# Hybrid attention and retention layer on eight cores: other order and other queue for DMAs where the attention starts, one ScalarE step moved at the end

## The chip, the cores and the metric

The kernel runs as one program on the 8 cores of one Trainium2 chip. Each core has TensorE (PE, matrix products), VectorE (DVE), ScalarE (ACT), GpSimd (POOL) and SyncE (SP), which here only issues DMAs. The cores don't exchange data: six of them work on the long sequence and two on the short one, each for its own 768 tokens and for the context that these need. The metric is the time of one launch on the device, that of the slowest core, in microseconds (us).

## The reference

Two requests, of 1024 and 4096 tokens, with a model width of 1024, go through one layer with shared weights. Half of the heads do a 2-D neighbourhood attention, half a retention in both directions:

```python
def encoder_layer(x, c, norm_gain, w_ada, b_ada, w_in, na_q_gain, na_k_gain, na_rpb,
                  ret_decay_f, ret_decay_b, ret_out_gain, w_out):
    mod = jax.nn.silu(c) @ w_ada + b_ada
    shift, scale, gate = jnp.split(mod, 3, axis=-1)
    h = rms_norm(x, norm_gain) * (1 + scale[:, None]) + shift[:, None]
    proj = h @ w_in
    ...
    qa = rms_norm(to_heads(qa, NA_HEADS), na_q_gain) * (NA_HEAD_DIM ** -0.5)
    ka = rms_norm(to_heads(ka, NA_HEADS), na_k_gain)
    na = neighborhood_attention(qa, ka, to_heads(va, NA_HEADS), na_rpb)
    na = na.transpose(0, 2, 1, 3).reshape(B, T, NA_WIDTH) * jax.nn.silu(ga)
    ...
    fwd = retention_chunkwise(qr, kr, vr, lg_f, strict=False)
    bwd = flip(retention_chunkwise(flip(qr), flip(kr), flip(vr), lg_b, strict=True))
    ret = rms_norm((fwd + bwd).transpose(0, 2, 1, 3), ret_out_gain).reshape(B, T, RET_WIDTH) * jax.nn.silu(gr)
    mix = jnp.concatenate([na, ret], axis=-1) @ w_out
    return x + gate[:, None] * mix
```

The attention works on a grid of rows of 64 tokens; a query sees a window of 8 rows and 16 columns, with a relative bias. The retention goes over chunks of 128 tokens.

## The kernel before

**Tiles and visits.** Tokens are worked on in tiles of 128. A core goes through 54 visits `w`: in each a tile `x` is projected on two blocks of 512 columns of `w_in` (`project(w, 0)` and `project(w, 1)` on PE, 24 matmuls each, because each factor is split into a high and a low part and three products are summed). Visits 0 to 9 and 26 to 47 ("A") make keys and values of the retention; 10 to 19 ("B") keys and values of the attention; 20 to 25 ("C") its queries and gates; 48 to 53 ("D") queries and gates of the retention. `A2` is 26, `D0` 48. For a tile, ScalarE makes the high part (`high`, x_hi), GpSimd the low one (`low`, x_lo), and DVE takes a projection out of its bank (`affine`, y) and rotates it (`rotate`, rope_products and k_rot).

**The attention's steps.** In visits 27 to 47 the attention runs between the projections: 48 steps `s` (a unit of tokens, a pair of heads). A step needs two DMAs of queries (`load_queries`, q_step), values (`load_values`, v_step), a bias table (`load_table`), and every second step keys (`load_kT`). In a visit there are 8 phases; a step is spread over several of them: `score(2s)`, `score(2s+1)` on PE (bank<-kT,q_step); GpSimd has put table and mask together before that (`mask_table`, biased<-table,row_mask); DVE adds and takes the minimum (`add_bias`, biased<-bank,biased, with neg_max); ScalarE exponentiates (`exponentiate`, probs<-biased); PE turns the result (`turn_probs`, bank<-ident,probs); DVE and ScalarE take a half each (`take_probs`, probs_T<-bank); PE multiplies with the values (`value`).

**What sets the order.** Everything is written out by hand: each engine runs its list in order, and waits on semaphores stand in the list. All DMAs but ten small ones at the start are issued by SP, one after the other; a wait in this list holds back all that stands behind it. The loop over `w` on SP asks `slots_in(w)` for the steps `t` whose loads belong into the visit: 0 and 1 in visit 26, 2 in 27, 3 and 4 in 28, 5 in 29. `load_table(2)` waits until GpSimd has used the first table buffer (`table_masked`), `load_queries(s)` until the scores of two steps ago are done (`scored`).

**Places that the change touches.** `store_heads(v)` writes the normed queries of a tile (head_parts) to the scratch tensor q_d, with 8 DMAs; the last, `store_heads(25)`, stands in SP's list of visit 26. head_parts lies where k_dec of the retention lies: `decay_keys(26)` on ScalarE waits for these stores. `store_y1(25)` writes the last gate tile (ag_d). `load_gate_half` reads gates back (ag_in, 4 DMAs each); they are used from visit 31 on. In the D visits SP issues per tile `load_parts(m)`: na_d, part_d and rg_d into mix, part_in and rg_in; then come `o_square(m)` (ACT, squared<-part_in), `o_mean` (DVE), `o_power` (POOL), `o_mix` (DVE, mix<-part_in,o_stat,rg_in), `turn_mix` (PE, bank<-ident,mix), `o_high` (ACT, m_hi), `o_low` (DVE, m_lo) and `project_out` (PE, bank<-w_hi,m_hi). `load_w_out(1)` is one DMA of 2048 KB, whose rows `w_out_high(8)` to `(15)` on ScalarE and `w_out_low` on DVE split. `begin_part(n)` waits until the previous part is stored.

## Time and profile before

| | us |
|---|---|
| median of 3 runs | 870.59 |
| the 3 runs | 869.89, 870.59, 871.08 |
| the profiled execution | 870.71 |
| its span on the slowest core, core 7 | 868.6 |
| spans of the eight cores | 859.0 to 868.6 |

On core 7 the engines are busy for PE 827.5 us (95% of the span), weight load 681.9 (79%), DVE 534.0 (61%), ACT 316.1 (36%) and POOL 258.7 (30%). The time of a launch is its span and about 2.1 us around it (870.71 less 868.6). The matmuls overlap in the records: a busy PE of 95% means that the other 5% are gaps, each of which has a name in the view of the waits.

### The profile page before, as it was taken

The numbers are of one execution on the slowest core, as the hardware profiler recorded it, in microseconds if no ns is written. First come the engines' busy times: TensorE is split into PE (matmuls) and PEld (weight loads), VectorE is DVE, ScalarE is ACT, GpSimd is POOL, SyncE is SP. The second block draws the span as 40 slices with busy tenths as digits, with TensorE's granted clock in tenths as the row PEclk, the third lists the DMA queues.
The fourth block names the chain that finished last, engine by engine and source line by source line (L and its number), as shares of the span: only waits on it lengthen the run. The fifth ranks groups of instructions, "written<-read, shape, count | busy, mean of one in ns | idle before, by whom it ended". The sixth has DMA issues, their size and how long they took to land.

```text
span 868.6 us, 12310 instructions; the slowest of 8 cores (859.0 to 868.6 us)
## 1 busy us (share of the span) xinstructions
PE 827.5 (95%) x4268; PEld 681.9 (79%) x4268; DVE 534.0 (61%) x981; ACT 316.1 (36%) x636; POOL 258.7 (30%) x179
## 2 busy tenths in 40 slices
PE   0799999999999999999999999999999999999998
PEld 0677888788888788778888888888788888888786
DVE  5896678558876487534446545544577936675742
ACT  0623433334432445334443543433245442423210
POOL 1231312245443233523444354433121131311000
PEclk9999999999999999999999999999999999999999
DMA  8961974369865776799887798762184454457432
GB/s 248 333 230 38 269 222 116 116 188 294 234 168 150 209 217 185 209 268 249 237 254 226 223 274 245 214 194 88 43 295 158 143 211 162 155 176 244 146 102 74
DMA packets 104532, 169.46 MB, mean 195 GB/s; under 512 B 30423, under 2 KB 65239, under 8 KB 100887
## 3 DMA queue, kind: packets, MB, share of 16 engines
q1 hardware_dynamic: 103184, 168.60, 64.1%
q8 instruction: 34, 0.56, 0.3%
q10 hardware_dynamic: 1287, 0.08, 0.1%
q14 instruction: 27, 0.22, 0.1%
HBM read 140.28 MB, written 32.29 MB: 199 GB/s over the span
## 4 chain that ended last, share of the span: by engine, by line
PE 81%; DMA 7%; DVE 5%; SPq 2%; ACT 2%; issue 2%; POOL 1%; DVEq 0%; POOLq 0%; ACTq 0%
PE bank L1646 59%; PE bank L1811 6%; PE bank L1652 3%; PE bank L1768 3%; DMA ada<-in_ada 3%; DMA xT<-in_xT 2%; PE bank L1744 2%; PE bank L1756 2%; DVE bias L1205 2%; DMA rg_in<-rg_d 1%; DMA q_step<-q_d 1%; DMA table<-table_d 1%; SPq L490 1%; PE bank L1688 1%; PE bank L1629 1%
## 5 line engine op out<-in xcount | busy, mean ns | idle before, releaser
L1646 PE MATMUL bank<-w_hi,x_hi 128*128 128x512 f32 x864 | 354.5, 410 | 5.4 <-DVE w_lo L1189 5.0
L1646 PE MATMUL bank<-w_hi,x_lo 128*128 128x512 f32 x864 | 339.8, 393 | 0.0
L1646 PE MATMUL bank<-w_lo,x_hi 128*128 128x512 f32 x864 | 339.7, 393 | 0.0
L794 POOL TENSOR_TENSOR x_lo<-xT,x_hi 128x1024 fp32r<-128x1024 f32 x54 | 129.8, 2403 | 262.9 <-ACT x_hi L888 262.9
L1646 PEld LDWEIGHTS bank<-w_hi,x_hi 128*128 128x128 f32 x864 | 164.2, 190 | 41.9 <-issue 5.2
L1646 PEld LDWEIGHTS bank<-w_hi,x_lo 128*128 128x128 f32 x864 | 163.5, 189 | 36.1
L1646 PEld LDWEIGHTS bank<-w_lo,x_hi 128*128 128x128 f32 x864 | 164.1, 190 | 32.1 <-issue 2.2
L1262 DVE SCALAR_TENSOR_TENSOR y<-bank,x_rstd,bias 128x512 f32<-128x512 f32 x96 | 71.3, 744 | 28.1 <-PE bank L1646 22.1
L888 ACT ACTIVATE x_hi<-xT 128x1024 fp32r<-128x1024 f32 x54 | 57.0, 1055 | 55.0 <-DMA xT<-in_xT 33.3
L995 ACT ACTIVATE probs<-biased,neg_max 128x480 f32<-128x480 f32 x48 | 33.3, 695 | 102.6 <-DVE neg_max L1396 102.5
L816 POOL TENSOR_TENSOR biased<-table,row_mask 128x480 f32<-128x480 f32 x48 | 50.1, 1053 | 69.1 <-ACT probs L995 43.2
L1396 DVE CUSTOM_DVE_ANT_0 biased<-bank,biased 128x480 f32<-128x480 f32 x48 | 31.4, 655 | 53.1 <-PE bank L1744 53.0
L1325 DVE TENSOR_TENSOR normed<-y,stat 128x512 f32<-128x512 f32 x16 | 46.0, 2877 | 24.8 <-POOL stat L805 24.8
L805 POOL TENSOR_TENSOR stat<-stat,minus_half 128x8 f32<-128x8 f32 x16 | 29.1, 1818 | 100.2 <-DVE stat L1320 100.2
L923 ACT ACTIVATE k_dec<-k_rot,expo 128x128 f32<-128x128 f32 x104 | 33.1, 390 | 69.6 <-DVE k_rot L1286 64.2
L1189 DVE SCALAR_TENSOR_TENSOR w_lo<-w_raw,mod,w_hi 128x512 fp32r<-128x512 f32 x64 | 54.4, 875 | 5.2 <-ACT w_hi L905 2.4
L1403 DVE COPY probs_T<-bank 120x512 f32<-120x512 f32 x24 | 16.6, 690 | 48.9 <-PE bank L1756 48.9
L905 ACT ACTIVATE w_hi<-w_raw,mod 128x512 fp32r<-128x512 f32 x64 | 41.3, 709 | 0.0
L1811 PE MATMUL bank<-w_hi,m_hi 128*128 128x512 f32 x96 | 38.6, 402 | 0.9 <-DVE m_lo L1460 0.9
L1811 PE MATMUL bank<-w_hi,m_lo 128*128 128x512 f32 x96 | 37.6, 392 | 0.0
L1811 PE MATMUL bank<-w_lo,m_hi 128*128 128x512 f32 x96 | 37.6, 392 | 0.0
L800 POOL TENSOR_TENSOR x_rstd<-x_sum,minus_half 128x1 f32<-128x1 f32 x32 | 24.7, 772 | 42.0 <-DVE x_sum L1226 37.1
(141 smaller groups left out, 950.7 us busy)
## 6 DMA issues: line engine op xcount, KB each, us to landing
xT<-in_xT SPq DMA_DIRECT2D x54, 512.0 KB, 4.9
x_tok<-in_x SPq DMA_DIRECT2D x32, 512.0 KB, 7.4
w_raw<-in_w_in SPq DMA_DIRECT2D x16, 1024.0 KB, 8.2
table<-table_d SPq DMA_DIRECT2D x24, 480.0 KB, 7.7
kT<-kT_d SPq DMA_DIRECT2D x12, 768.0 KB, 7.0
ada<-in_ada SPq DMA_DIRECT2D x6, 1024.0 KB, 21.1
q_step<-q_d SPq DMA_DIRECT2D x48, 128.0 KB, 5.8
v_step<-v_d SPq DMA_DIRECT2D x24, 240.0 KB, 5.6
```

What stands on the lines that cost most here:

```text
L794: nc.gpsimd.tensor_tensor(x_lo[:, v % 2], xT[:, v % 2], x_hi[:, v % 2].bitcast(F32), ALU.subtract).then_inc(lo_made, 1)
L816: nc.gpsimd.tensor_tensor(rows(biased[j % 4][:]), rows(table[s % 2][:, h]), row_mask[:, step(s)[0]].unsqueeze(2).to_broadcast([P, KR, KC]) ...
L888: nc.scalar.activation(x_hi[:, v % 2], xT[:, v % 2], ACT.Copy).then_inc(hi_made, 1)
L905: nc.scalar.activation(w_hi[b % 4][:, k], raw[:, k], ACT.Copy, scale=mod[:, 0, k:k + 1]).then_inc(w_hi_made, 1)
L923: last = nc.scalar.activation(k_dec[:, v % 2, head(h)], k_rot[:, v % 2, head(h)], ACT.Copy, scale=decay_w[:, h, r:r + 1])
L995: nc.scalar.activation(probs[:, j % 4], biased[j % 4][:], ACT.Exp, scale=-1.0, bias=neg_max[:, j % 4:j % 4 + 1], accum_out=sums[:, j // 2 ...
L1189: V.scalar_tensor_tensor(out=w_lo[b % 4][:, k], in0=raw[:, k], scalar=mod[:, 0, k:k + 1], in1=w_hi[b % 4][:, k].bitcast(F32), op0=ALU.mult ...
L1262: V.scalar_tensor_tensor(out=(y1 if n else y0)[:, v % 2], in0=proj_bank(v, n)[:], scalar=x_rstd[:, slot(v):slot(v) + 1], in1=bias_buffer(b ...
L1325: V.tensor_tensor(heads8(normed[:]), heads8(y0[:, v % 2]), stat[:, 2].unsqueeze(2).to_broadcast([P, NH, NHD]), ALU.mult).then_inc(h_normed, 1)
L1396: V.tensor_tensor_reduce(out=biased[j % 4][:], in0=score_bank[j % 2][:, 0:KEYS], in1=biased[j % 4][:], scale=1.0, scalar=3.0e38, op0=ALU.a ...
L1646: last = T.matmul(to, x[:, par, k], wt[b % 4][:, k], start=(k == 0 and j == 0), stop=(k == KB - 1 and j == 2))
L1811: last = T.matmul(bank[2 + f % 2][:], x[mix_buffer(m)][:, k], wt[out_place[n]][:, k], start=(k == 0 and j == 0), stop=(k == KB - 1 and j = ...
```

## The change

Nothing is computed otherwise; DMAs and one ScalarE operation stand at other places. In visit 26 SP now issues the first keys and queries ahead of the first table, and for step 1 queries, values and the gate store ahead of the third table and the second keys. `store_heads(25)` leaves SP: ScalarE issues its 8 DMAs in visit 27, behind `high(28)` and ahead of the first `exponentiate`. The first two `load_gate_half` move from step 2 to step 5. At the end `load_w_out(1)` moves behind `load_parts(3)`, and in ScalarE's list `o_high(2)` stands ahead of `o_square(3)`.

```diff
+        def store_heads_by(eng, v):
+            n = v - B0
+            eng.wait_ge(h_lo_made, n + 1)
+            for odd in range(2):
...
@@ sync, loop over w
                     if t == 0:
-                        load_table(0)
                         load_kT(0)
                         load_queries(0)
-                    if t == 2:
+                        load_table(0)
+                    if t == 5:
                         load_gate_half(0)
                         load_gate_half(1)
+                    if t == 1:
+                        load_queries(1)
+                        load_values(0)
+                        store_y1(A2 - 1)
                     if t + 1 < STEPS:
                         load_table(t + 1)
                     if t % 2 and (t + 1) // 2 < STEPS // KINDS:
                         load_kT((t + 1) // 2)
-                    if 0 < t < STEPS:
+                    if 1 < t < STEPS:
                         load_queries(t)
-                    if 0 <= t - 1 < STEPS:
+                    if 0 < t - 1 < STEPS:
                         load_values(t - 1)
@@
-                    load_w_out(1)
...
-                if v >= 0 and (group(v) == "B" or own(v) >= 0):
+                if v >= 0 and (group(v) == "B" or own(v) >= 0) and w != A2:
...
-                if w == A2:
-                    store_heads(A2 - 1)
@@
                     load_parts(n - 3)
+                if n == OWN:
+                    load_w_out(1)
@@ scalar
+                if w == A2 + 1:
+                    store_heads_by(act, A2 - 1)
@@
             take_turned(OWN - 1)
+            o_high(2)
             o_square(3)
-            o_high(2)
             begin_part(OWN - 1)
```

First place: SP's list in visit 26, from which PE's first scores are fed (table, keys kT, queries q_step, values v_step, gate store ag_d, stores of the query heads q_d), before:

```order
L594 DMA table_111<-table_d 128x960 [waits table_stored,projected]
L585 DMA kT_109<-kT_d 128x2x768 [waits heads_stored1,heads_stored0,projected]
L563 DMA q_step_113<-q_d 64x2x256 [waits heads_stored1,heads_stored0,projected]
L563 DMA q_step_113<-q_d 64x2x256
L594 DMA table_112<-table_d 128x960
L594 DMA table_111<-table_d 128x960 [waits table_masked]
L585 DMA kT_110<-kT_d 128x2x768
L563 DMA q_step_114<-q_d 64x2x256 x2
L575 DMA v_step_115<-v_d 120x4x128 [waits y1_stored1,y1_stored0]
L474 DMA ag_d<-y_95 128x512 [waits silu_done]
L490 DMA q_d<-head_parts 64x4x64 [waits h_lo_made]
```

and now:

```order
L588 DMA kT_109<-kT_d 128x2x768 [waits heads_stored1,heads_stored0,projected]
L566 DMA q_step_113<-q_d 64x2x256 [waits heads_stored1,heads_stored0,projected]
L566 DMA q_step_113<-q_d 64x2x256
L597 DMA table_111<-table_d 128x960 [waits table_stored,projected]
L597 DMA table_112<-table_d 128x960
L566 DMA q_step_114<-q_d 64x2x256 x2
L578 DMA v_step_115<-v_d 120x4x128 [waits y1_stored1,y1_stored0]
L492 DMA ag_d<-y_95 128x512 [waits silu_done]
L597 DMA table_111<-table_d 128x960 [waits table_masked]
L588 DMA kT_110<-kT_d 128x2x768
```

The keys and queries of step 0 now lead, the values and queries of step 1 stand ahead of the table that waits on `table_masked`, and q_d is gone.

Second place: SP's list in visit 27 up to the queries of step 2, for the scores that PE waits for a second time, before:

```order
L490 DMA q_d<-head_parts 64x4x64 x7
L405 DMA xT<-in_xT 128x1024 [waits lo_made]
L409 DMA x_tok<-in_x 128x1024 [waits x_squared]
L414 DMA trig<-in_trig 128x192 [waits multiplied]
L608 DMA ag_in_127<-ag_d 32x512 [waits y1_stored1,y1_stored0,projected]
L608 DMA ag_in_127<-ag_d 32x512 x3
L608 DMA ag_in_128<-ag_d 32x512 x4
L594 DMA table_112<-table_d 128x960 [waits table_masked]
L563 DMA q_step_113<-q_d 64x2x256 [waits scored]
```

and now:

```order
L423 DMA xT<-in_xT 128x1024 [waits lo_made]
L427 DMA x_tok<-in_x 128x1024 [waits x_squared]
L432 DMA trig<-in_trig 128x192 [waits multiplied]
L597 DMA table_112<-table_d 128x960 [waits table_masked]
L566 DMA q_step_113<-q_d 64x2x256 [waits scored]
```

The last 7 of the q_d stores and the 8 loads ag_in no longer stand ahead of these queries.

Third place: ScalarE's list in visit 27, before its first exponentiate, before:

```order
L888 ACTIVATE x_hi<-xT 128x1024 [waits projected,xT_in0]
L995 ACT_TABLE_LOAD
L995 ACTIVATE probs,sums<-biased_117,neg_max 128x480 [waits biased_made]
L893 ACTIVATE x_tok,x_sum<-x_tok 128x1024 [waits x_tok_in0]
L995 ACTIVATE probs,sums<-biased_118,neg_max 128x480 [waits biased_made]
L923 ACTIVATE k_dec<-k_rot,expo 128x128 [waits heads_stored1,kv_done,heads_stored0,rotated]
L923 ACTIVATE k_dec<-k_rot,expo 128x128 x3
L923 ACTIVATE k_dec<-k_rot,expo 128x128 [waits kv_done,rotated]
L923 ACTIVATE k_dec<-k_rot,expo 128x128 x3
```

and now:

```order
L894 ACTIVATE x_hi<-xT 128x1024 [waits projected,xT_in0]
L411 DMA q_d<-head_parts 64x4x64 [waits h_lo_made]
L411 DMA q_d<-head_parts 64x4x64 x7
L1001 ACT_TABLE_LOAD
L1001 ACTIVATE probs,sums<-biased_117,neg_max 128x480 [waits biased_made]
L899 ACTIVATE x_tok,x_sum<-x_tok 128x1024 [waits x_tok_in0]
L1001 ACTIVATE probs,sums<-biased_118,neg_max 128x480 [waits biased_made]
L929 ACTIVATE k_dec<-k_rot,expo 128x128 [waits heads_stored1,kv_done,heads_stored0,rotated]
L929 ACTIVATE k_dec<-k_rot,expo 128x128 x3
```

The 8 stores stand behind x_hi of tile 28 and ahead of the table load and of all that ScalarE does for the attention.

## Rows read from the trace of the kernel before

**Rows 1.** Page, first line: span of core 7, and of all cores.

```profile
span 868.6 us, 12310 instructions; the slowest of 8 cores (859.0 to 868.6 us)
```

**Rows 2.** Waits of PE, core 7: who was waited for, us in total, times, longest.

```profile
PE bank L1744 <- DMA q_step<-q_d: 4.0, 2, 2.1
...
PE bank L1796 <- DVE mix L1453: 1.4, 1, 1.4
...
PE bank L1811 <- DVE m_lo L1460: 0.9, 1, 0.9
```

**Rows 3.** Timeline of PE, core 7: start us, us, line, tiles, count [idle before <-releaser].

```profile
361.12 1.13 PE L1744 MATMUL bank<-kT,q_step 128*128 128x480 f32 x2 [1.91 <-DMA q_step<-q_d]
...
369.22 0.60 PE L1756 MATMUL bank<-ident,probs 128*120 128x128 f32 x4
...
372.88 0.60 PE L1756 MATMUL bank<-ident,probs 128*120 128x128 f32 x4
...
385.17 1.17 PE L1744 MATMUL bank<-kT,q_step 128*128 128x480 f32 x2 [2.14 <-DMA q_step<-q_d]
...
388.62 0.60 PE L1756 MATMUL bank<-ident,probs 128*120 128x128 f32 x4
```

**Rows 4.** Timeline of PE, core 0, same place as rows 3.

```profile
362.66 0.71 PE L1744 MATMUL bank<-kT,q_step 128*128 128x480 f32 x2 [3.60 <-DMA q_step<-q_d]
...
369.14 0.60 PE L1756 MATMUL bank<-ident,probs 128*120 128x128 f32 x4
```

**Rows 5.** Windows of core 7: us, PE busy (x), the others, PEclk, DMA share, GB/s.

```profile
359.00:365.00 6.00, 4.09 (x11) 3.15 (x11) 3.81 (x6) 3.12 (x6) 4.53 (x6) 0.72 0.59 165
```

**Rows 6.** Timeline of SP, core 7, where the attention starts: start, us of issue.

```profile
352.57 2.32 SPq L563 DMA_DIRECT2D q_step<-q_d  x2
...
364.47 6.92 SPq L490 DMA_DIRECT2D q_d<-head_parts  x8
...
377.60 1.24 SPq L563 DMA_DIRECT2D q_step<-q_d  x2
```

**Rows 7.** Timeline of ACT, core 7, first exponentiate.

```profile
357.95 1.06 ACT L888 ACTIVATE x_hi<-xT 128x1024 fp32r<-128x1024 f32 x1 [1.99 <-PE bank L1646]
...
362.99 0.69 ACT L995 ACTIVATE probs<-biased,neg_max 128x480 f32<-128x480 f32 x1 [2.68 <-DVE neg_max L1396]
```

**Rows 8.** Timeline of ACT, core 7, at the start: its own DMA issues, and a table load.

```profile
2.91 0.21 ACT L878 ACTIVATE silu_c<-cond 128x8 f32<-128x8 f32 x1 [0.23 <-DMA cond<-in_c]
2.92 0.36 ACTq L880 DMA_DIRECT2D norm_gain<-in_norm_gain  x1
...
7.52 0.73 ACTq L883 DMA_DIRECT2D lg<-in_decays  x1
...
40.20 1.28 ACT L1046 ACT_TABLE_LOAD   x1
...
41.50 0.21 ACT L1046 ACTIVATE lg<-lg 128x8 f32<-128x8 f32 x1
```

**Rows 9.** Timeline of DVE, core 7: affine and rotate of tile 26, then those of 27.

```profile
357.03 0.74 DVE L1262 SCALAR_TENSOR_TENSOR y<-bank,x_rstd,bias 128x512 f32<-128x512 f32 x1
...
361.29 0.74 DVE L1262 SCALAR_TENSOR_TENSOR y<-bank,x_rstd,bias 128x512 f32<-128x512 f32 x1
...
364.85 0.15 DVE L1226 TENSOR_SCALAR x_sum<-x_sum 128x1 f32<-128x1 f32 x1 [1.89 <-ACT x_tok L893]
...
368.04 0.75 DVE L1262 SCALAR_TENSOR_TENSOR y<-bank,x_rstd,bias 128x512 f32<-128x512 f32 x1 [0.72 <-PE bank L1646]
...
371.13 0.68 DVE L1403 COPY probs_T<-bank 120x512 f32<-120x512 f32 x1
```

**Rows 10.** Core 7: DMA issues of 785 to 790 us (KB, us to landing), SP, ACT.

```profile
w_raw<-in_w_out SPq DMA_DIRECT2D x1, 2048.0 KB, 12.1
...
786.35 0.43 SPq L636 DMA_DIRECT2D w_raw<-in_w_out  x1
...
803.62 2.22 ACT L1022 ACTIVATE w_hi<-w_raw 128x512 fp32r<-128x512 f32 x4
```

More of the change, by code:

```diff
@@ L395, in mix_buffer @@
             return m % 4
+        def store_heads_by(eng, v):
+            n = v - B0
+            eng.wait_ge(h_lo_made, n + 1)
+            for odd in range(2):
+                rows = slice(odd * NHD, (odd + 1) * NHD)
+                for p in range(2):
+                    src = head_parts[rows, n % 2, p].bitcast(F32)
+                    if group(v) == "B":
+                        eng.dma_start(kT_d.rearrange("d (j x) t -> d j x t", x=2)
+                                      [p * NHD:(p + 1) * NHD, :, odd, n * P:(n + 1) * P], src
+                                      ).then_inc(heads_stored[n % 2], 16)
+                    else:
+                        i, half = own(v) // 2, own(v) % 2
+                        for k in range(KINDS):
+                            eng.dma_start(q_d[p, :, i * KINDS + k].rearrange("d (j x) t -> d j x t", x=2)
+                                          [:, :, odd, half * W:(half + 1) * W], src[:, :, k * W:(k + 1) * W]
+                                          ).then_inc(heads_stored[n % 2], 16)
         block = ctx.enter_context(nc.Block())
@@ L476, in store_heads @@
             def store_heads(v):
-                n = v - B0
-                sp.wait_ge(h_lo_made, n + 1)
-                for odd in range(2):
-                    rows = slice(odd * NHD, (odd + 1) * NHD)
-                    for p in range(2):
-                        src = head_parts[rows, n % 2, p].bitcast(F32)
-                        if group(v) == "B":
-                            sp.dma_start(kT_d.rearrange("d (j x) t -> d j x t", x=2)
-                                         [p * NHD:(p + 1) * NHD, :, odd, n * P:(n + 1) * P], src
-                                         ).then_inc(heads_stored[n % 2], 16)
-                        else:
-                            i, half = own(v) // 2, own(v) % 2
-                            for k in range(KINDS):
-                                sp.dma_start(q_d[p, :, i * KINDS + k].rearrange("d (j x) t -> d j x t", x=2)
-                                             [:, :, odd, half * W:(half + 1) * W], src[:, :, k * W:(k + 1) * W]
-                                             ).then_inc(heads_stored[n % 2], 16)
+                store_heads_by(sp, v)
             def load_block(b, half):
```

## The prediction

> **What bounds the kernel now.** I read the page first: PE is busy for 95% of the span, and the slowest of the cores ends at 868.6 us [rows 1]. So the time moves only where PE stands still. Next the waits of PE: apart from the first 60 us, which the change doesn't touch, three kinds lie where it acts: 4.0 us in two waits for queries, 1.4 us for DVE's mix and 0.9 us for DVE's low part [rows 2]. Then PE's timeline around them. The first score ought to start at 361.12 - 1.91 = 359.21 and starts at 361.12; the score of step 2 waits for 2.14 us, to 385.17 [rows 3]. Both waits cost more than their length: from score(0) to the first turn_probs core 7 needs 369.22 - 361.12 = 8.10 us, and core 0, with the same list, 369.14 - 362.66 = 6.48 us [rows 3, 4]. The granted clock says why: 0.72 between 359 and 365 us, which is a mixture of the 1.2 and the 2.4 GHz level, after PE had stood still [rows 5]. Core 0 stood still longer (3.60 us) and kept the upper level, so the low level follows such a wait on some cores only.
>
> Last SP's timeline. The queries of step 0 are issued at 352.57 behind a table; those of step 2 only at 377.60, because SP spends 6.92 us from 364.47 on the eight stores q_d, and eight loads ag_in follow [rows 6]. SP is a queue of issues here, and its order decides what lands late.
>
> **The sum, part by part,** on core 7 of the profiled execution.
>
> *First queries.* With keys and queries ahead of the table, 480 KB less travel ahead of them and they are issued about 0.5 us earlier. The wait is 1.91 us, and the low clock behind it cost 8.10 - 6.48 = 1.62 us: 3.53 us can go. Even if the queries come 1 us late it costs nothing extra, as the next paragraph but one shows. The first table lands later in exchange; ScalarE used what comes of it at 362.99 [rows 7], and will not be ready for it before 364.6 (below), which hides 1.6 us of that; what is beyond is within the bounds below.
>
> *Queries of step 2.* Without q_d and ag_in ahead of them they are issued about 11 us earlier (6.92 us, and eight issues of ag_in at about 0.5), near 367 and some 13 us ahead of their score. The wait of 2.14 us goes. Behind it, two phases took 372.88 - 369.22 = 3.66 us at the upper clock, so one takes 1.83, but this one took 388.62 - 385.17 = 3.45: 1.62 us more [rows 3]. Together 3.76 us. The loads ag_in go to visit 29, where SP waits for scores anyway, and are used two visits later: nothing.
>
> *The eight stores on ScalarE.* This is the price. ScalarE hands over x_hi of tile 28 at 357.95 [rows 7]. Its own DMA issues may begin while an activation runs: one started at 2.92, an operation at 2.91 [rows 8]. Eight of them, at the start of the program, took from 2.92 to 7.52 + 0.73 = 8.25, that is 5.33 us [rows 8]. So they end at 363.3, and with a table load of 1.28 us [rows 8] the first exponentiate starts at 364.6 where it started at 362.99 [rows 7]. PE wants its result for turn_probs(0) at 359.21 + 6.48 = 365.7; it ends at 365.3. That just fits. What doesn't fit is the longer loop: DVE's second add_bias stands behind a small x_sum operation, which waits for ScalarE's x_tok, which stands behind exponentiate(0). x_sum came 364.85 - 362.99 = 1.86 us behind the start of the exponentiate [rows 7, 9]: now at 366.5. Add 0.15 and 0.74 us: the add_bias ends at 367.35. Then come affine and rotate of tile 27 ahead of the copy probs_T. They took 371.13 - 368.04 = 3.09 us here and 361.29 - 357.03 = 4.26 us for tile 26 [rows 9]; I take the middle, 3.7, because GpSimd is busy beside both. With the copy's 0.68 us probs_T is there at 371.7. PE wants it for turn_probs(1) at 365.7 + 3.66 = 369.35. **New wait: 2.4 us.** Bounds: with 3.09 it is 1.75; with issues as slow as SP's (6.92 us for the eight [rows 6]) and 4.26 it is 4.5, and 5.5 if the issues can't start beside x_hi. Should the low clock follow it too, 1.6 us come on top. If ScalarE's queue took the stores at no cost the new wait would be nothing. Since this wait is counted from 359.21, queries up to 2 us late disappear in it.
>
> *What the stores free.* decay_keys(26) waits for them. They are issued by 363.3, not by 371.4, and ScalarE comes to it at about 368. The cover is 3 us; if it were gone, key_values(26) on PE would wait.
>
> The Trainium skill ("DMA: Bandwidth & Descriptors", section "Issuing engines are not separate DMA queues") says that DMAs issued from several engines share the same 16 DMA engines, and that a second issuer saves issue time alone. Here, [rows 5] show a DMA share of 0.59 and [rows 6] 6.92 us of issue time, so issue time is what this stage lacks; by the rule and by the rows the gain is the same.
>
> *The end.* The waits of 0.93 and 1.40 us, 2.33 in all [rows 2], come from parts 3 landing late beside the 2048 KB of w_out, and from o_high(2) standing behind o_square(3). With w_out issued behind the parts and the two swapped, both go. The price: w_out took 12.1 us to land from 786.35, and ScalarE first used it at 803.62 [rows 10]. Issued at 793.1 it lands at 805.2, 1.6 us after that. ScalarE then splits four rows (2.22 us), DVE three, then weigh(5), finish(1) and o_low(3), on which PE's fourth output block waits. Before, DVE was through with o_low(3) about 1 us ahead of PE, and its list had 2 us of work there that can now be done earlier; but PE comes 2.33 us sooner. I take a new wait of 0.3 us, with 0 and 2.3 (all the gain lost) as bounds.
>
> Sum: 868.6 - 3.53 - 3.76 - 2.33 = 859.0; + 2.4 + 0.3 = 861.7 for the span; with the 2.1 us around it **863.8 us**. The median of the runs (870.59) lies 0.1 below the profiled execution (870.71), so no correction. Core 7 may not be the slowest then: the shortest span is 859.0 us [rows 1], the same as core 7 without its waits, so the eight should come close to one another.
>
> **The rivals.**
> 1. *Forecast:* a wait of 1.7 to 3.5 us at turn_probs(1), clock kept: 863.1 to 864.9. Chance 0.45.
> 2. *The new wait brings the low clock,* as two of two did on core 7, but not that on core 0: 863.8 + 1.6 = 865.4, up to 867 with slower issues. 0.20.
> 3. *The loop through ScalarE is shorter* than its rows say, as issues overlap more: the wait is 0 to 1.7 us: 861.1 to 863.1. 0.15.
> 4. *w_out becomes the bound at the end:* it lands 2 us later than 805.2, o_low(3) is late, and the 2.33 us come back: about 866. For it: SP's next large loads; against: the same bytes in all. 0.06.
> 5. *The table load costs more when the next operation is ready.* In the rows of this case nothing follows a load but the next operation (40.20 + 1.28 = 41.48, next at 41.50 [rows 8]); if something of its length did, exponentiate(0) would end 1.3 us later, and both turns with it: 865.1. 0.04. The Trainium skill ("ScalarE: Activation LUTs", section "What ACT_TABLE_LOAD costs") adds a drain of about 1.38 us to each switch; by it the estimate would be 865.2, and the trace so far speaks against it.
> 6. *The order isn't the cause,* the DMA engines are: the queries still land late. Then only the end gains: 868.4. Against it, the share of 0.59 in the window of the first wait [rows 5]. 0.05.
> 7. *Slower than before:* the eight issues clog ScalarE. Two q_step issues took SP 2.32 us [rows 6], 1.16 each. The kernel is slower once the wait and its low clock exceed 11 us, that is from 1.5 us an issue; at 1.6 it is 873. 0.05.
>
> **How the numbers follow.** The range from 861.5 to 868.5 takes cases 1 to 6 without the best part of 3 and the worst of 2, some 0.85. A measurement of this kernel can tell about 0.2% (1.7 us) from no change. Faster by more than that (below 868.9): cases 1 to 5 and most of 6, 0.92. Within it: 0.04, from 6 and 7. Slower (above 872.3): 0.04.
>
> **What would show it.** In the profile of the changed kernel: no wait of L1744's scores for q_step above 1.5 us on any core (if not, case 6). PE's bank<-ident,probs waits for DVE's probs_T by 1.7 to 3.5 us, once; no such wait means case 3. Eight ACTq issues of q_d from about 358 in 5.3 us; 9 us or more is case 7. The first probs starts 1.28 us behind the last issue, or later in case 5. PEclk in the window behind the wait: below 0.9 is case 2. At the end PE's waits for mix and m_lo are gone, w_out lands around 805, and w_hi follows it at once; a new wait for m_lo above 1 us is case 4. The forecast is wrong if PE waits at a place that isn't named here, or if visit 28 and after show new waits for tables or keys.

## The result, and the profile after

The changed kernel takes **868.75 us** (median of 12 runs, 866.78 to 933.61), the kernel before on the same chip 870.83 us (12 runs). The ratio is 0.9977, with a 95% interval from 0.9967 to 0.9988: 2.0 us faster, by an interval that excludes no change. The forecast was 863.8 us, and the time lies above the range's upper end of 868.5. A second comparison on another chip gave 0.9975 (0.996 to 0.999). (Some executions run with one die or both at a lower granted clock, whatever the kernel: ratios leave them out, and mean spans of cores are taken from dies at full clock only.)

The profiled execution took 868.49 us. Its page has, for [rows 1]:

```profile
span 866.4 us, 12310 instructions; the slowest of 8 cores (861.9 to 866.4 us)
```

PE's waits on its slowest core, core 0, which answer to [rows 2]:

```profile
PE bank L1764 <- DVE probs_T L1411: 2.4, 1, 2.4
PE bank L1737 <- DVE weighted L1367: 2.3, 1, 2.3
...
PE bank L1752 <- DMA q_step<-q_d: 0.5, 1, 0.5
```

The waits for mix and for m_lo are gone, on every core. That for queries is down to 0.5 us. Two new ones stand in their place: 2.4 us for probs_T and 2.3 us for weighted. PE's timeline at the first of them, for [rows 3, 4]:

```profile
360.24 0.71 PE L1752 MATMUL bank<-kT,q_step 128*128 128x480 f32 x2 [0.54 <-DMA q_step<-q_d]
...
366.87 0.65 PE L1764 MATMUL bank<-ident,probs 128*120 128x128 f32 x4
...
373.10 0.62 PE L1764 MATMUL bank<-ident,probs 128*120 128x128 f32 x4 [2.37 <-DVE probs_T L1411]
```

Score(0) was due at 359.70, its start less its wait (call this time S), and came 0.54 us late. Turn_probs(1) stood still for 2.37 us. What it stood for is read backwards, on VectorE, for [rows 9]:

```profile
364.82 0.66 DVE L1404 CUSTOM_DVE_ANT_0 biased<-bank,biased 128x480 f32<-128x480 f32 x1 [3.77 <-POOL biased L822]
...
367.89 0.15 DVE L1234 TENSOR_SCALAR x_sum<-x_sum 128x1 f32<-128x1 f32 x1 [2.41 <-ACT x_tok L899]
368.01 0.66 DVE L1404 CUSTOM_DVE_ANT_0 biased<-bank,biased 128x480 f32<-128x480 f32 x1
...
368.60 0.75 DVE L1270 SCALAR_TENSOR_TENSOR y<-bank,x_rstd,bias 128x512 f32<-128x512 f32 x1
...
372.27 0.68 DVE L1411 COPY probs_T<-bank 120x512 f32<-120x512 f32 x1
```

and on ScalarE, for [rows 7, 8]:

```profile
358.44 1.06 ACT L894 ACTIVATE x_hi<-xT 128x1024 fp32r<-128x1024 f32 x1 [2.00 <-PE bank L1654]
358.46 6.24 ACTq L411 DMA_DIRECT2D q_d<-head_parts  x8
364.74 1.28 ACT L1001 ACT_TABLE_LOAD   x1 [5.24 <-issue]
366.03 0.70 ACT L1001 ACTIVATE probs<-biased,neg_max 128x480 f32<-128x480 f32 x1
...
366.72 1.04 ACT L899 ACTIVATE x_tok<-x_tok 128x1024 f32<-128x1024 f32 x1
...
368.71 0.70 ACT L1001 ACTIVATE probs<-biased,neg_max 128x480 f32<-128x480 f32 x1 [0.85 <-DVE neg_max L1404]
```

The eight q_d issues begin beside x_hi, as forecast, and take 6.24 us. The table load stands directly behind them, exponentiate(0) behind that, then x_tok (366.72), x_sum (367.89), the second add_bias (368.01), affine and rotate (368.60 to 372.27), and probs_T. But VectorE's first add_bias was late too: at 364.82 it had waited 3.77 us for GpSimd's masked table, and GpSimd for the table itself:

```profile
363.68 3.85 POOL L822 TENSOR_TENSOR biased<-table,row_mask 128x480 f32<-128x480 f32 x4 [11.12 <-DMA table<-table_d]
```

Table(0), asked for behind the queries now, landed at 363.7. The first score's result was there at 361. The add_bias ended at 365.48, though, still ahead of the end of ScalarE's table load (366.02), and the exponentiate followed the load at once.

At the end, first SP's issues (for the SP row in [rows 10]), then ScalarE, VectorE and PE, all of core 0:

```profile
789.67 0.43 SPq L639 DMA_DIRECT2D w_raw<-in_w_out  x1
790.14 0.43 SPq L634 DMA_DIRECT2D part_d<-part  x1
```

```profile
w_raw<-in_w_out SPq DMA_DIRECT2D x1, 2048.0 KB, 12.3
...
part_d<-part SPq DMA_DIRECT2D x1, 256.0 KB, 12.5
```

```profile
794.17 0.63 ACT L1033 ACTIVATE squared<-part_in 128x512 f32<-128x512 f32 x1
802.74 1.14 ACT L994 ACTIVATE part<-bank,expo 128x128 f32<-128x128 f32 x4 [7.93 <-DMA part_d<-part]
803.75 2.20 ACT L1028 ACTIVATE w_hi<-w_raw 128x512 fp32r<-128x512 f32 x4
```

```profile
804.43 1.90 DVE L1444 TENSOR_TENSOR w_lo<-w_raw,w_hi 128x512 fp32r<-128x512 f32 x3 [5.96 <-ACT w_hi L1028]
806.24 0.68 DVE L1367 TENSOR_TENSOR weighted<-bank,within 128x512 f32<-128x512 f32 x1
```

```profile
804.34 0.39 PE L1819 MATMUL bank<-w_hi,m_lo 128*128 128x512 f32 x1
806.98 1.16 PE L1737 MATMUL bank<-rv_odd,weighted 128*128 128x128 f32 x8 [2.25 <-DVE weighted L1367]
807.89 0.61 PE L1819 MATMUL bank<-w_hi,m_hi 128*128 128x512 f32 x1
808.30 0.63 PE L1819 MATMUL bank<-w_lo,m_hi 128*128 128x512 f32 x1
```

The store of part(4) is issued right behind the 2048 KB of w_out. It lands 12.5 us later, begin_part(5) on ScalarE stands 7.93 us for it, and w_hi, w_lo, weighted and PE's intra(5) stand behind begin_part in this order. Behind PE's wait the matmuls come 0.43 us apart instead of 0.23, up to 811.6: the granted clock between 806 and 813 us is 0.76 on this core, a mixture of 1.2 and 2.4 GHz, which costs 1.8 us more (nine matmuls, 0.20 us each).

**All eight cores.** The time is that of the slowest of eight, so I add up, for each core of a profiled execution, PE's waits in the stages that the change touches. The column probs_T has both waits of turn_probs: for VectorE's probs_T and for ScalarE's exponentiate (probs), the latter 0.3 us at most in the profile after. Means over the cores, in us, and the span from S to the end:

| profiled execution | queries | probs_T | end (mix, m_lo or weighted) | from S to the end (standard deviation) |
|---|---|---|---|---|
| before | 3.5 (1.5 to 5.2) | 0.0 | 1.4 (0 to 2.4) | 505.6 (2.8) |
| after | 0.9 (0.3 to 2.4) | 2.1 (0 to 3.4) | 1.6 (0.9 to 2.3) | 505.4 (1.2) |

What is left of the last column without the waits is 500.7 and 500.8 us; 499.6 is the least of the sixteen cores, and what I looked up of the rest is low clock. So on the mean core the change exchanges 4.9 us of waits for 4.6. Over all comparisons, the span of a core at full clock is **864.05 us before (340 core spans, standard deviation 3.1) and 864.02 us after (184, standard deviation 1.6)**. The mean core didn't move. What moved is the spread, and with it the slowest of eight: where all cores were at full clock the slowest stood 4.1 us above the mean core before (31 executions) and 2.3 us after (19).

### The profile page after: what moved, and what is told of

Same layout as the page of the kernel before. It is cut to its first block, busy times and chain, and to the rows that moved or that the text cites. A ratio compares the mean times of both kernels' runs of the same rounds, so it can differ in the third digit from the quotient of the medians.

```text
span 866.4 us, 12310 instructions; the slowest of 8 cores (861.9 to 866.4 us)
## 1 busy us (share of the span) xinstructions
PE 824.3 (95%) x4268; PEld 680.2 (79%) x4268; DVE 533.5 (62%) x981; ACT 316.1 (36%) x636; POOL 258.6 (30%) x179
## 4 chain that ended last, share of the span: by engine, by line
PE 84%; DMA 5%; DVE 4%; ACT 2%; issue 2%; SPq 1%; ACTq 1%; POOL 0%; DVEq 0%; POOLq 0%
PE bank L1654 62%; PE bank L1819 6%; PE bank L1660 3%; PE bank L1776 3%; DMA xT<-in_xT 3%; PE bank L1764 2%; PE bank L1752 2%; DVE bias L1213 2%; DMA part_d<-part 1%; DMA q_step<-q_d 1%; PE bank L1696 1%; PE bank L1637 1%; ACT k_dec L929 1%; ACTq L411 1%; PE bank L1737 1%
```

## The experiments

Line numbers shift by a few between kernels; names don't. The first four were compared on one chip.

**e1, the start alone.** The end is as before:

```diff
                     load_residual(1)
+                    load_w_out(1)
...
-                if n == OWN:
-                    load_w_out(1)
...
-            o_high(2)
             o_square(3)
+            o_high(2)
```

> The changed kernel with the end as in the kernel before: the second half of w_out is asked for ahead of the last tiles' loads again, and o_square(3) stands ahead of o_high(2) on ScalarE. Theory A (the start pays about what was forecast, and the end gives its gain back): first and second query waits gone (3.53 + 3.76 us with their low clock), in their place PE's wait for probs_T of 2.4 us and about 0.9 us in smaller pieces, on some cores 1.6 us of low clock: 2.4 to 4.0 us faster than the kernel before, that is 866.8 to 868.4 us, about 867.6, and the waits for mix and m_lo (1.4 + 0.9 us) are back at the end. Rival B (the start is what fell short, since the low clock follows the new wait wherever it is; the end brought its 2.0 us): within 0.5 us of the kernel before, 870.3 to 871.3 us.

Measured: 1.0003 (0.9976 to 1.0029) of the kernel before; mean core 864.3 us (92 core spans, deviation 1.9). PE's waits on the mean core: queries 0.9, probs_T 1.9, end 1.9. So the time fell where rival B put it, but not for B's reason: the end shows no gain either (e2). Theory A's 2.4 to 4.0 us of gain are refuted. I had still counted them on the slowest core. The cores are nearly as even as in the changed kernel, so its slowest core should have gained too. The time doesn't show it: the interval is 2.3 us to either side, wide through one run of 875.5 us, and leaves that open.

**e2, the end alone.** The kernel before with the diff of e1 turned round.

> The kernel before with only the end of the change: the second half of w_out behind the loads of mix(3), o_high(2) ahead of o_square(3). Theory A: the waits for mix and m_lo go (2.33 us), and in their place PE waits 0.9 to 2.3 us for weighted (intra(5)), with up to 1.75 us of low clock behind it: between 1.4 us faster and 1.7 us slower than the kernel before, about the same (870.5 us). Rival B: the end alone is worth 2.0 to 2.3 us, 868.5 us; then no wait of over 1 us for weighted shows on the slowest core.

Measured: mix and m_lo gone, weighted 0.8 us on the mean core (0.2 to 1.2), queries as before (3.3; up to 5.7). The mean core took 864.0 us (24 core spans). Only two of its times can be compared (868.9, 869.6), too few for a ratio; the kernel before had 863.8 on this chip (160 core spans). Theory A's end holds by the mean core, no gain worth 2 us, with a smaller new wait than in the whole change.

**e3, part(4)'s store ahead of w_out.**

```diff
                 if n == OWN:
+                    store_part(OWN - 2)
                     load_w_out(1)
...
-                if n > 1:
+                if 1 < n < OWN:
                     store_part(n - 2)
```

> The changed kernel with one line more: the store of part(4) to part_d is issued ahead of the 2048 KB load of w_out instead of behind it. Theory A (the store lands with w_out because it is queued behind it, and begin_part(5) stands for it on ScalarE): begin_part(5) starts by 798.5 us on core 0 instead of 802.74, then w_hi of block 8 waits for w_out itself, which lands some 12.3 us behind its own issue at about 790.3, so near 802.6: it starts 1.1 us earlier than 803.75, and so does weigh(5): PE's wait for weighted 1.1 us instead of 2.25. About 1 us faster than the changed kernel (867.7 us), 0 to 2.8 us with the low clock. Rival C (w_out's own landing gates this, part_d only shares it): w_hi starts 0.4 us later or at the same time, and the time is that of the changed kernel (868.7) or 0.5 us above.

Measured: 0.9969 (0.9954 to 0.9985) of the kernel before; mean core 862.65 us (64 core spans), 1.1 below the kernel before on this chip, and 1.4 below the changed kernel, which ran on others. The profile, ScalarE of core 0, and the store:

```profile
795.50 1.14 ACT L995 ACTIVATE part<-bank,expo 128x128 f32<-128x128 f32 x4 [2.92 <-PE bank L1727]
799.44 2.19 ACT L1029 ACTIVATE w_hi<-w_raw 128x512 fp32r<-128x512 f32 x4 [2.81 <-DMA w_raw<-in_w_out]
```

```profile
part_d<-part SPq DMA_DIRECT2D x1, 256.0 KB, 4.2
```

begin_part(5) waits for PE now, not for the store. w_hi then waits for w_out itself, which lands 11.3 us behind its issue (788.11 to 799.4); in the changed kernel w_hi started 14.1 us behind it. PE's wait for weighted is 0.2 us on the mean core. Theory A holds, with at least the gain expected; rival C is refuted. The Trainium skill ("DMA: Bandwidth & Descriptors", section "Queues, rings and completion order") says that each DMA engine takes a queue's descriptors in the order of its ring. The two kernels agree: the same 256 KB land 12.5 us behind their issue when they stand behind w_out, and 4.2 us when they stand ahead of it.

**e4, weigh(5) ahead of w_out_low.**

```diff
+            weigh(OWN - 1)
             for p in range(8, 11):
                 w_out_low(p)
-            weigh(OWN - 1)
             finish(1)
```

> The changed kernel with weigh(5) ahead of w_out_low(8..10) on VectorE: nothing of it needs w_out. Theory A: PE's wait for weighted (0.9 to 2.3 us) is gone on every core, and with it the low clock behind it on core 0; but m_lo(3) still needs m_hi(3), which stands behind w_hi(8..11) on ScalarE and ends at 806.9 on core 0, so m_lo(3) is there at about 808.3 to 808.9, and the seventh half tile of output wants it at 807.0: a new wait of 1.3 to 1.9 us for m_lo. 0.4 to 2.5 us faster than the changed kernel, about 867.7 us. Rival D (the wait for weighted costs nothing at the end, since the last stores or the kernel's tail set it): the same time as the changed kernel within 0.3 us.

Measured: 0.998 (0.9964 to 0.9995) of the kernel before, mean core 863.5 us (76 core spans), 0.3 below the kernel before on this chip, 0.6 below the changed kernel on others. The wait for weighted is gone on all cores. In its place stands, as expected, one for m_lo(3), 0 to 1.3 us, 0.5 on the mean core; on core 5:

```profile
PE bank L1819 <- DVE m_lo L1468: 1.3, 1, 1.3
```

So a third of the 1.6 us came back at the next thing behind ScalarE's queue. Rival D isn't refuted by this run: the mean core of one and the same kernel, the one before, lay at 863.8 on one chip and 864.4 on another, so 0.6 us is no clear difference. e10 below refutes it: beside the changed kernel on one chip it has no wait at the end (1.3 us less), 0.6 us less at the start, and is 2.3 us shorter.

**e5 to e8** have no times that can be compared, for the reason in brackets at the top. Their profiles still count: from 2 us ahead of S to 13 us behind it PE's granted clock was 1.00 on the cores of e5, e7 and e8 (0.97 in one place, on core 5 of e7), though on many of these cores S itself lies at 375 to 380 us and not near 359. So waits can be read core by core.

> The changed kernel itself, on the chip of the three kernels that follow, to compare them with and to see the change again beside the kernel before. The first four comparisons gave a mean span of the undisturbed cores of 864.0 us for the changed kernel and 863.8 for the kernel before (standard deviations 1.6 and 3.1). Theory F (the change takes the late queries' chance away and with it the spread between cores, and leaves the mean core where it was): mean span within 0.5 us of the kernel before, standard deviation of the spans 1.6 us against 3, time of the slowest core 0.5 to 2 us below. Rival: the mean core is 2 us faster too, as it should be if the gain of the slowest core were the kernel's.

e5 (the changed kernel): queries 0.3, probs_T 2.8 us on the mean core. Theory F had only 4 core spans here; it is settled by e11.

**e6, the end rebuilt.**

```diff
             begin_part(OWN - 1)
-            for p in range(8, 12):
-                w_out_high(p)
             o_high(3)
-            for p in range(12, 16):
+            for p in range(8, 16):
                 w_out_high(p)
...
+            weigh(OWN - 1)
+            finish(1)
+            cross_part(OWN - 1)
+            o_low(3)
             for p in range(8, 11):
                 w_out_low(p)
-            weigh(OWN - 1)
-            finish(1)
-            o_low(3)
-            cross_part(OWN - 1)
+            finish_part(OWN - 1)
             for p in range(11, 14):
                 w_out_low(p)
-            finish_part(OWN - 1)
             finish(2)
```

with the store of part(4) first, as in e3.

> The changed kernel with another order at its end: the store of part(4) ahead of the load of w_out on SP; o_high(3) ahead of w_out_high(8..11) on ScalarE; on VectorE weigh(5), finish(1), cross_part(5) and o_low(3) ahead of w_out_low(8..), nothing of which w_out is needed for. Theory A: PE waits neither for weighted (0.9 to 2.3 us in the changed kernel, mean of the eight cores 1.6) nor for m_lo or for mix between 795 and 815 us; the blocks of w_lo are there by 810, wanted from 812.5. Mean span of a core 1.6 to 2.0 us below the changed kernel's, about 862.2; time 866.5 to 867.3 us. Rival D (a later wait takes it back: the last stores or the loads of part(5) set the end): mean span as with part(4)'s store first alone (862.65) or above.

Measured: on none of the eight cores does PE wait at the end any more, for weighted, m_lo or mix. The time is left to e9 and e10, which contain it.

**e7, mean_x behind rotate.**

```diff
-                        if e == 1 and w + 1 in STAT_OF:
+                        if e == 1 and w + 1 in STAT_OF and w != A2 + 1:
                             mean_x(STAT_OF[w + 1])
...
                             rotate(w)
+                            if w == A2 + 1 and w + 1 in STAT_OF:
+                                mean_x(STAT_OF[w + 1])
```

> The changed kernel with VectorE's mean_x of visit 27 (x_sum) behind add_bias(1), affine and rotate instead of ahead of add_bias(1). Theory G (the new wait for probs_T is a chain through x_tok: exponentiate(0), x_tok, x_sum, add_bias(1), affine and rotate, probs_T): add_bias(1) starts right behind add_bias(0), affine when its bank is there (some 1.6 us earlier), so probs_T comes 1.6 us earlier: the mean of the eight cores' waits falls from 2.1 to 0.5 us; mean span 1.5 us below the changed kernel's. Rival H (the transfers of table(0) set it): probs_T is as late as it was. A third way, less likely: x_lo of the next visit stands behind x_rstd on GpSimd, and PE waits for it at the next project.

Measured: probs_T 1.8 us on the mean core against e5's 2.8 (0.4 to 3.0). The chain through x_tok is real, and worth 1 us of this wait, of the 1.5 forecast. But on cores 3, 4 and 6 PE then waited 3.5, 3.4 and 0.6 us for k_dec, 0.9 us on the mean core, which e5 didn't (more on it in the next section). What holds VectorE next is on core 1:

```profile
382.97 0.75 DVE L1270 SCALAR_TENSOR_TENSOR y<-bank,x_rstd,bias 128x512 f32<-128x512 f32 x1 [2.16 <-POOL x_rstd L806]
```

affine(27) needs x_rstd, and on GpSimd that stands behind the masks of the late table(0). Rival H has that part right.

**e8, the stores on SP, in the stretch in which SP waits.**

```diff
                         store_y1(A2 - 1)
+                        store_heads(A2 - 1)
...
-                if w == A2 + 1:
-                    store_heads_by(act, A2 - 1)
```

> The changed kernel with the last query heads stored by SP again, in the stretch in which SP waits there (between the store of y1 and the load of table(2), 359.5 to 365.6 us on core 0), ScalarE issuing none. Theory I (ScalarE's eight issues, 6.2 us, hold the table load and exponentiate(0) up): exponentiate(0) starts when biased is there: by core (0 to 7) 0.5, 2.1, 0.9, 2.4, 1.3, 2.1, 2.1 and 1.5 us earlier, mean 1.6; PE's mean wait for probs_T 2.1 to 0.5 us; mean span 1.5 us below the changed kernel's. Rival H (biased waits for table(0) in any case): 0.5 us on every core and a mean span within 0.4 us of the changed kernel's. Rival J: SP's eight issues push table(2), kT and xT behind them and PE waits there instead, span as before or longer.

Measured: probs_T 1.3 us, queries 0.8 (e5: 2.8 and 0.3). ScalarE on core 2:

```profile
359.58 1.28 ACT L1002 ACT_TABLE_LOAD   x1
363.04 0.70 ACT L1002 ACTIVATE probs<-biased,neg_max 128x480 f32<-128x480 f32 x1 [2.18 <-DVE neg_max L1403]
```

The table load comes right behind x_hi, and exponentiate(0) now waits for VectorE. So the issues on ScalarE did cost (theory I), by about 1.5 us in probs_T. A third of it returns as late queries of step 2, which SP asks for behind its eight stores (rival J in small).

**e9 and e10, all three corrections, and without e7's.**

> The changed kernel with three corrections together: its end rebuilt (as in e6), the last query heads stored by SP behind the store of y1 (as in e8), and mean_x of visit 27 behind rotate (as in e7). Counted by core from the first score's due time S to the end of the span, with 499.6 us for a core that waits for nothing and runs at full clock. Expected: no wait at the end (changed kernel 1.6 us on the mean core), probs_T and q_step together 1 us (changed kernel 3.0): 500.6 us and less than 1 us of low clock, 501.2 on the mean core against 505.4 for the changed kernel. Mean span about 860.5 us, time of the slowest core 864 to 865 us. Rival K (the two corrections of the start don't add, since affine(27) then waits for x_rstd, which stands behind the masks of table(0) and table(1) on GpSimd): q_step and probs_T together still 2 us, 502.3 on the mean core, time 866.

> The same without moving mean_x: end rebuilt and heads stored by SP. Expected: no wait at the end, q_step and probs_T together 2.1 us as in e8 (mean of its eight cores): 501.7 us plus under 1 us of low clock, 502.3 on the mean core, 3 us below the changed kernel; time 865.5 to 866.5 us. If it equals e9, moving mean_x is worth nothing beside the stores; if e9 is 1 us below, the way through x_tok still counted.

| kernel | waits: queries, probs_T, end | mean core (core spans, deviation) | slowest core, median | ratio to before (95%) |
|---|---|---|---|---|
| before | 3.5, 0.0, 1.4 | 864.4 (108, 3.1) | 870.2 | 1 |
| e11, changed | 0.3, 2.8, 1.3 | 864.1 (84, 1.5) | 868.2 | 0.9975 (0.996 to 0.999) |
| e9 | 1.6, 1.6, 0.0 | 861.5 (56, 1.9) | 866.2 | 0.9947 (0.9928 to 0.9965) |
| e10 | 0.8, 1.7, 0.0 | 861.7 (40, 1.5) | 865.8 | 0.9941 (0.992 to 0.9962) |

(The waits of before are those of its first profile; the rest was compared on one chip.) Rival K holds: moving mean_x gives nothing beside the stores. Both kernels beat the changed one on the mean core, by 2.6 us (e9, where 3.5 were expected) and 2.3 us (e10).

**e11, the changed kernel beside them.**

> The changed kernel beside the two above and the kernel before. Theory F: its mean undisturbed core is within 0.5 us of that of the kernel before, with about half the standard deviation (1.6 against 3.1 us), and its slowest core 0.5 to 2 us below. Rival: the mean core is 2 us faster, as the slowest is.

Theory F holds: mean core 864.1 against 864.4 us, half the deviation, slowest core 2.0 us lower. The rival, that the mean core gains 2 us, is refuted by standard errors of 0.2 and 0.3 us.

**e12, x_rstd ahead of the masks** (e9 and this):

```diff
+                if w == A2:
+                    x_power(STAT_OF[w + 1])
                 for t in slots_in(w):
                     if t < STEPS:
                         mask_table(2 * t)
                         mask_table(2 * t + 1)
-                if w + 1 in STAT_OF:
+                if w + 1 in STAT_OF and w != A2:
                     x_power(STAT_OF[w + 1])
```

> e9 with x_rstd of tile 27 ahead of the four masks of table(0) and table(1) on GpSimd instead of behind them; its x_sum is there at 354 us. Theory L (in e9 affine(27) waited for x_rstd, which ended at 367.95 on core 0, 7.25 us behind S; table(0), asked for behind the queries, held it): affine(27) starts when PE has filled its bank, 6.3 to 6.8 us behind S, and probs_T comes 0.7 to 1.2 us earlier: the mean of q_step and probs_T together 2.2 us (3.2 in e9); from S to the end 502.3 on the mean core (503.35 in e9); time 865 to 866 us. Rival: the bank is no earlier than x_rstd was, and the time is that of e9 and e10 (865.7 to 866.2) within 0.3 us.

Measured: 0.9923 (0.99 to 0.9946) of the kernel before, mean core 860.2 us (40 core spans, standard error 0.4), slowest core 865.4 (median of three). It is the lowest ratio of these kernels, and its interval lies below that of the changed one (0.996 to 0.999). With those of e9 and e10 it overlaps, and it ran on another chip. On core 6, where S was 359.42:

```profile
365.29 0.75 DVE L1270 SCALAR_TENSOR_TENSOR y<-bank,x_rstd,bias 128x512 f32<-128x512 f32 x1
...
366.96 2.62 DVE L1291 TENSOR_TENSOR rope_products<-y,trig 128x256 f32<-128x256 f32 x1
```

affine(27) starts 5.9 us behind S; in the changed kernel it was 8.9 (core 0), in e9 about 7.5. Theory L holds for the start of affine, but probs_T came only 0.5 us earlier on the mean core (1.15 against 1.6 us), because rotate took longer (last section).

**e13, table(0) first again** (e10 and this):

```diff
+                        load_table(0)
                         load_kT(0)
                         load_queries(0)
-                        load_table(0)
```

> e10 with table(0) asked for ahead of kT(0) and the first queries again, as in the kernel before. Theory M (the order of those first loads is a trade between two waits of about the same size: whatever is asked for first lands first): PE's waits for q_step go back up to 2.5 to 3.5 us on the mean core, with low clock behind those over 3 us, those for probs_T fall to 0 to 0.3; the spread between cores grows to a standard deviation of over 2 us; mean span 861.5 to 863.5 us (861.7 in e10), time 867 to 869 us. Rival N (queries first was the whole gain, the late table costs nothing): q_step 3.5 us and probs_T as in e10 (1.8), mean span 864. Rival O (the queries are late because of the stores, not of the table): q_step as in e10 (1.0), probs_T 0: mean span 860.5, time 864.5.

Measured: 0.9954 (0.9936 to 0.9972) of the kernel before; mean core 861.2 us (40 core spans, standard error 0.45), deviation 2.8; slowest core 867.3. Queries 2.1 us on the mean core (0.6 to 3.7), probs_T 0.2. On core 4:

```profile
PE bank L1750 <- DMA q_step<-q_d: 3.7, 1, 3.7
```

```profile
357.55 2.38 POOL L824 TENSOR_TENSOR biased<-table,row_mask 128x480 f32<-128x480 f32 x2 [6.03 <-DMA table<-table_d]
```

The table is there at 357.5, 6 us earlier than on core 0 of the changed kernel, and the queries are late. That is theory M: by the mean core the two orders are the same within their errors (861.2, and 861.7 in e10), but table first has twice the deviation and 1.5 us more on the slowest core. (The two ran on different chips; beside the kernel before they stand at 0.9954 and 0.9941, and those intervals overlap. The kernel before had deviations of 3.1 and 3.2 us there.) Queries first is not less waiting. It is waiting that leaves the cores more even.

## Why the prediction was wrong

*What bounds the kernel: the step that failed first.* The prediction took the 4.0 us of query waits of core 7, their low clock, and its end waits, 9.6 us in all, off that core's 868.6, and wrote that the others would come close to it. Core 7 was the slowest of that execution because these waits and their low clock had hit it hardest: 509.4 us from its S to its end, 502.2 on the core hit least. The mean core had 4.9 us of such waits. Spans of 859.0 to 868.6 in the header [rows 1] were a sample of chance, not a slow core and seven fast ones: which core is slowest changed from run to run. The mean core gains what the mean waits lose, and the kernel gains besides what the spread loses. In 340 core spans the deviation of 3.1 us makes the slowest of eight, drawn at random, 4.0 us worse than the mean; with 1.6 it is 2.2. The difference, 1.7 us, is nearly all of the 2.0 measured. Why the late queries hit some cores harder than others is open (last section).

*First queries, 3.53 us; queries of step 2, 3.76 us.* The mechanisms were right. The second wait was gone on every core of the changed kernel's profile. The first fell to 0.3 to 1.5 us on seven cores and stayed at 2.4 on core 2, above the 1.5 that was named as a bound. The sizes were core 7's.

*The DMA share.* The prediction leaned twice on the share of 0.59 [rows 5]: for "issue time is what this stage lacks", and against case 6. But that window runs from 359 to 365 us, and core 7's first queries had come by 361.12. While they travelled, core 7 of the kernel before shows

```profile
355.00:358.00 3.00, 3.00 (x15) 2.44 (x14) 1.98 (x6) 0.89 (x3) 0.00 (x0) 1.00 0.97 323
```

and the share of these three us is 0.93 to 1.03 on seven of the eight cores. So the DMA engines were nearly full there, and asking earlier need not mean landing in time: core 2 of the changed kernel still waits 2.4 us.

*The late table.* Priced at nothing within the wait X, since "ScalarE will not be ready before 364.6". In the first profile that was so on all eight cores: everywhere the first exponentiate starts within 0.02 us of the end of the table load. But the late table stands right behind. With the stores off ScalarE the exponentiate waits for VectorE (e8), and affine(27) waits for x_rstd, which stands behind the table's masks (e7); the prediction saw neither. e10 and e13 show the price there: what the queries gain on the mean core the table takes back.

*Eight stores on ScalarE, X = 2.4 us.* Their start beside x_hi is as forecast, their length 6.24 us on core 0 (5.5 to 6.9 over the cores) instead of 5.33. The chain to probs_T was named link by link, and affine to probs_T took 3.67 us where 3.7 was put. The waits for probs_T were 2.1 us on the mean core of the first profile (0 to 3.4 by core) and 2.8 in the next two: the term was about right. e8 shows the stores' part in it and e7 that of x_tok. Case 5 is refuted: 364.74 and 1.28 us make 366.02, and the exponentiate, whose input had been there since 365.5, started at 366.03. The Trainium skill ("ScalarE: Activation LUTs", section "What ACT_TABLE_LOAD costs") adds a drain to each switch; here no drain follows the load.

*What the stores free: "the cover is 3 us".* It was counted from the issue of the q_d stores, not from their landing. In the first profile PE had no wait there, but in e11, the same kernel, on core 4:

```profile
375.95 2.45 ACT L929 ACTIVATE k_dec<-k_rot,expo 128x128 f32<-128x128 f32 x8 [6.89 <-DMA q_d<-head_parts]
```

```profile
377.28 1.16 PE L1660 MATMUL bank<-y,k_dec 128*128 128x128 f32 x8 [1.44 <-ACT k_dec L929]
```

The last store was issued by 364.3, and decay_keys(26) stood for it until 375.95. With the stores on ScalarE seven of 64 profiled cores have such a wait, of 0.3 to 3.5 us; with the stores on SP in visit 26 (e8, e9, e10, e12, e13) none of 40 has.

*The low clock behind X, case 2.* It came on three of eight cores of the first profile: 0.79 on core 1 (371 to 379 us, behind 3.4 us of waiting), 0.80 on core 3 (behind 2.0), 0.79 on core 6 (behind 3.1). Core 5 waited 3.0 us and core 0 2.4, both with 1.00 behind it. In e5 five cores had it, in e11 none. A chance of 0.20 is too small where each of eight cores can show it and the slowest counts.

*The end, Y = 0.3 us: the term that was sized wrong.* It was 1.6 us on the mean core, 2.25 on core 0, with 1.8 us of low clock behind it, which the bounds (0 to 2.3) didn't hold. w_out itself was not late. The prediction put its issue at 793.1, which no row shows; it was issued at 789.67 on core 0 and landed 12.3 us later, at 802.0, ahead of its first use before (803.62 on core 7). w_hi didn't follow at once but at 803.75. The prediction followed w_out to w_hi, w_lo and o_low(3). It gave no price to the other transfer behind w_out: the store of part(4), for which begin_part(5) waits, ahead of w_hi on the same engine. And it looked for PE's wait at m_lo(3) where weighted, one place ahead in the same list, came first. e3 shows the first (1.4 us less of this wait on the mean core for one line moved), e4 both.

## What to carry to other kernels

On a program whose time is the slowest of several cores, add up the waits of every core, not of the slowest one: a wait that varies from core to core costs its mean plus a share of its spread, and a change can be worth its whole gain by making all cores wait the same. When a load is moved behind others or ahead of them, list everything that is issued behind it on that queue, small stores above all, and who waits for each: a 256 KB store behind 2 MB lands with the 2 MB. And when the last wait of a chain is taken away, name the next one before counting the gain: here e4 and e8 each gave a third of their gain back to a wait one step on, and the moved mean_x in e9 all of it.

## What the runs showed of the hardware

A VectorE operation whose sources lie in SBUF stretched to the end of a GpSimd operation beside it. In e12, core 2:

```profile
365.46 2.62 DVE L1291 TENSOR_TENSOR rope_products<-y,trig 128x256 f32<-128x256 f32 x1
368.00 0.41 DVE L1292 TENSOR_TENSOR rope_products<-y,trig 128x256 f32<-128x256 f32 x1
```

```profile
364.94 2.85 POOL L802 TENSOR_TENSOR x_lo<-xT,x_hi 128x1024 fp32r<-128x1024 f32 x1
```

The first half of the rotation took 2.62 us, its equal right behind it 0.41: it began while x_lo ran and ended 0.3 us behind it. Cores 3, 6 and 7 have the same 2.62. That is where e12 lost most of what its earlier affine had gained. The Trainium skill ("SBUF — State Buffer", section "Who interferes with whom") calls the port pair that the two engines share an exclusive lock, and the trace agrees: the operation was stopped until x_lo was nearly through, not slowed by a share.

Issues of DMAs took 0.7 to 0.8 us each for the strided q_d stores of this stage, whichever engine issued them: eight took 6.24 us on ScalarE (core 0 of the changed kernel), 5.82 to 6.66 us on SP (e8, cores 2 and 4). They took longer where the DMA engines were fuller: on core 7 of the kernel before, eight took SP 5.09 us from 345.76 (DMA share 0.68 between 345 and 352 us) and 6.92 us from 364.47 (0.95 between 365 and 372). The 5.33 us at the program's start [rows 8] are of other DMAs, so no run separates what their shape does.

What stays open: why the queries land at such different times from core to core, in one execution of the kernel before (waits of 1.5 to 5.2 us). The DMA share in that stage of the changed kernel is 1.01 (core 0, 355 to 366 us), so transfers may stand in each other's way, but no run here separates that.
